# Gate tiles moved between the memory's short tiles, the memory's norm four slots sooner, and slots that begin on half of the weights' rows

### What does this kernel compute?

```
h = rms_norm(x, norm_w);  proj = h @ w_in          # a_u, a_v, a_z, ..., m_q, m_z, g
y_a = gelu(a_u) * mixed(gelu(a_v)) * silu(a_z)
kv = rms_norm(mem, mem_norm_w) @ m_w_kv;  mk, mv = split(kv)
mq = rms_norm(m_q per head of 128);  mk = rms_norm(mk per head of 128)
y_m = softmax(mq mk^T / sqrt(128)) mv * silu(m_z)
```

### What was edited?

Three things. The order of the tiles of the middle run: three `a_z` tiles (13 to 15 before) now stand between the `mv` tiles, and each `mq` tile stands between two short ones. The memory's norm starts in slot 18 instead of 22, two of its steps stand earlier within their slot, and its first transposes also wait for the modulation. In every `Dense` run a tile's first slot now waits for the first half of its weights, and for the second half in front of its thirteenth matmul.

```diff
             if slot.h == 0:
-                pe.wait_ge(self.w.low, 2 * slot.n + 2)
+                pe.wait_ge(self.w.low, 2 * slot.n + 1)
...
             product(pe, out, lhs, rhs, range(KT // 2))
+            if slot.h == 0:
+                pe.wait_ge(self.w.low, 2 * slot.n + 2)
             for work in self.beside:
                 work.tensor_mid(pe, s)
...
+            if t == 0:
+                pe.wait_ge(*self.needs)
             pe.wait_ge(self.scaled, t + 1)
...
-                              halved=range(16, 29))
+                              halved=range(13, 29))
...
+        late, self.tiles = self.tiles[13:16], self.tiles[0:13]
...
-                       tokens=MEM, **on(3 if j else 0)) for j in range(4)]
+                       tokens=MEM, **on(3)) for j in range(4)]
...
-        self.tiles += [mvs[0], mqs[0], mvs[1], mks[0], mqs[1], mvs[2], mks[1], mqs[2], mvs[3], mks[2], mqs[3], mks[3]]
+        for small, tile in zip(mvs + mks, late + mqs):
+            self.tiles += [small, tile]
+        self.tiles.append(mks[3])
...
-        mem = MemNorm(core, 22, A["mem"].rearrange("b (t p) d -> (b t) p d", p=P), self.col("mem_norm_w"), memT,
+        mem = MemNorm(core, 18, (modulation.final, 2), A["mem"].rearrange("b (t p) d -> (b t) p d", p=P), self.col("mem_norm_w"), memT,
```

More of the change, by code:

```diff
@@ L1281, with __init__ @@
 class MemNorm(Beside):
-    def __init__(self, core, first, src, gain, memT, ident, eps, room, stat):
+    def __init__(self, core, first, needs, src, gain, memT, ident, eps, room, stat):
         self.core, self.first, self.src, self.gain, self.ident, self.eps = core, first, src, gain, ident, eps
+        self.needs = needs
         self.memT, self.x, self.whole = memT, room[:, 0, :], room[:, 1, :]
@@ L1312, in scalar, with scalar_early @@
                            scale=1.0 / D).then_inc(self.rooted, 1)
+    def scalar_early(self, act, s):
         t = self.at(s, 3)
@@ L1332, in vector, with vector_early @@
                               self.gain.unsqueeze(2).to_broadcast([P, KT, P]), ALU.mult).then_inc(self.moved, 1)
+    def vector_early(self, dve, s):
         t = self.at(s, 3)
```

### What did one profiled run look like?

One profiled execution on the slowest core, in us unless ns is written; L12 is line 12 of the kernel. 1 busy time (PEld: TensorE's weight loads), 2 busy tenths in 40 slices (PEclk: granted clock), 3 DMA queues, 4 the chain that ended last, 5 costly groups with the idle time before them and its releaser, 6 DMA issues.

```text
span 1789.0 us, 22514 instructions
## 1 busy us (share of the span) xinstructions
PE 1738.0 (97%) x8828; PEld 1409.9 (79%) x8828; DVE 915.5 (51%) x1522; ACT 653.2 (37%) x1221; POOL 246.0 (14%) x412
## 2 busy tenths in 40 slices
PE   6999999999998999999999999999999999999998
PEld 4788887788887788778888788888887777777787
DVE  5148868655235754573233322368152455657764
ACT  5133338512234432662212211233313353444731
POOL 3012210188701100000000000282000000000000
PEclk8999999999999999999999999999999999999999
DMA  4121110336332210211111211242613111011033
GB/s 143 48 77 36 47 36 2 120 111 181 97 109 71 72 36 24 77 36 39 54 53 55 67 42 50 68 147 83 150 48 98 36 36 31 18 36 48 30 136 106
DMA packets 148276, 123.10 MB, mean 69 GB/s; under 512 B 10555, under 2 KB 133802, under 8 KB 147498
## 3 DMA queue, kind: packets, MB, share of 16 engines
q1 hardware_dynamic: 148170, 121.65, 22.5%
HBM read 108.37 MB, written 13.26 MB: 68 GB/s over the span
## 4 chain that ended last, share of the span: by engine, by line
PE 51%; DVE 3%; DMA 2%; ACT 1%; issue 1%; SPq 0%; DVEq 0%; ACTq 0%
PE psum L81 35%; PE psum L264 8%; PE psum L2630 2%; PE psum L2661 2%; PE psum L2644 1%; PE psum L1647 1%; DMA w_raw<-w_in 1%; DVE h2T L2267 0%; PE psum L921 0%; DMA ssm_U<-u_scratch 0%; PE psum L907 0%; PE psum L2426 0%; PE psum L2447 0%; PE psum L896 0%; ACT w_parts L196 0%
## 5 line engine op out<-in xcount | busy, mean ns | idle before, releaser
L81 PE MATMUL psum<-hT,w_parts 128*128 128x512 f32 x3360 | 798.3, 395 | 19.2 <-DVE hT L691 7.9
L81 PEld LDWEIGHTS psum<-hT,w_parts 128*128 128x128 f32 x3360 | 631.5, 189 | 156.8 <-issue 16.6
L207 DVE TENSOR_TENSOR w_parts<-w_raw,w_parts 128x1024 fp32r<-128x1024 f32 x91 | 115.0, 1263 | 394.5 <-ACT w_parts L196 394.4
L81 PE MATMUL psum<-h2T,w_parts 128*128 128x512 f32 x1248 | 297.1, 394 | 0.0
L81 PEld LDWEIGHTS psum<-h2T,w_parts 128*128 128x128 f32 x1248 | 231.0, 188 | 48.2 <-issue 1.5
L1441 ACT ACTIVATE gate<-psum,cols 128x512 f32<-128x512 f32 x48 | 33.0, 688 | 284.9 <-PE psum L81 284.9
L81 PE MATMUL psum<-y_high,wp_parts 128*128 128x512 f32 x384 | 129.0, 396 | 0.4 <-DVE ya_low L1499 0.3
L196 ACT CAST w_parts<-w_raw 128x1024 fp32r<-128x1024 f32 x91 | 94.7, 1041 | 32.2 <-DMA w_raw<-w_in 27.3
L81 PEld LDWEIGHTS psum<-y_high,wp_parts 128*128 128x128 f32 x384 | 72.1, 188 | 19.1 <-DVE wp_parts L1489 1.7
L264 PE MATMUL psum<-w_parts,y_parts 128*128 128x512 f32 x360 | 82.6, 391 | 0.6 <-DVE w_parts L257 0.6
L389 DVE RECIPROCAL x<-x 128x512 f32<-128x512 f32 x24 | 80.2, 3343 | 0.0
(11 more groups left out here) (374 smaller groups left out, 2283.9 us busy)
## 6 DMA issues: line engine op xcount, KB each, us to landing
w_raw<-w_in SPq DMA_DIRECT2D x188, 256.0 KB, 3.4
middle_a<-ada_w SPq DMA_DIRECT2D x32, 384.0 KB, 3.7
w_raw<-w_out SPq DMA_DIRECT2D x16, 512.0 KB, 4.0
qkT<-x SPq DMA_DIRECT2D x8, 512.0 KB, 8.5
w_raw<-m_w_kv SPq DMA_DIRECT2D x16, 256.0 KB, 3.2
base<-x SPq DMA_DIRECT2D x8, 512.0 KB, 4.3
x_kept<-x_ring SPq DMA_DIRECT2D x8, 512.0 KB, 2.7
base<-x_kept SPq DMA_DIRECT2D x8, 512.0 KB, 3.6
```

The costliest lines, as they stand in the source:

```text
L81: last = pe.matmul(out, lhs(a, k), rhs(b, k), start=(k == 0 and n == 0), stop=(k == depth - 1 and n == 2))
L207: dve.tensor_tensor(self.parts[:, u, LO, :, :], self.raw[:, :, :], self.parts[:, u, HI, :, :].bitcast(F32), ALU.subtract).then_inc(self.lo ...
```

### What were the times without the change?

| | |
|---|---|
| median of 3 runs | 1791.22 us (1789.07 to 1792.32) |
| profiled execution, its own time | 1790.78 us |
| its span | 1789.0 us |
| PE busy | 1738.0 us, 97% |
| DVE, ACT, POOL busy | 51%, 37%, 14% |
| granted clock of TensorE, mean | 0.994 |

### What happened to the run time?

Slower: a run takes 0.57% more time than it did.

The changed kernel takes 1800.88 us, the median of four runs (1798.0 to 1803.36), the kernel before 1791.28 us (four runs, 1789.07 to 1792.32). The ratio is 1.0057 with a 95% interval of 1.0045 to 1.0069: slower, by 9.6 us between the medians and by 8 to 12 us by the interval. The profiled execution took 1799.74 us, its span is 1798.0 us (1789.0 before), and its mean granted clock is 0.991 (0.994 before). So 9.0 us of span have to be found.

The account below looks back on a forecast made before the run. PE, busy 97% of the span, bounds the kernel, so only waits and clock can move: 1790.8 - 7.2 (weights) - 1.6 (today's dip) + 13.5 (bank 1) + 5.0 (dips) = 1800.5 us, range 1794.5 to 1804.

Parts of the forecast that it names:

- Weight waits, 7.2 us gone: PE's seven waits for the low part of split weights in the changed stretch all go, 7.2 us.
- Bank 1, 3 x 4.5 = 13.5 us: At mq1, mq2, mq3 PE waits 4.5 us each; bank 1 free 8.02 us after T, a query tile's second slot's end.
- Bank 2 just free: At a query tile's second slot, bank 2 is free at T + 13.27, PE there about T + 13.9: no wait.
- Dips, 3 x 1.65 = 5.0 us: Behind each of the three 4.5 us gaps PE's clock drops, costing 1.65 us each, 5.0 us; bounds 0 and 7.8.
- the upper bound taken from the gap of 6.77 us: Largest clock loss allowed behind each new gap: 2.6 us, 7.8 us for all three.
- The rival without dips (0.20): The bank waits come at the three query tiles but the clock stays up: 1795.9 us, chance 0.20.
- Today's dip, 1.6 us gone: The clock loss behind the old 2.18 us gap ahead of a query tile goes with that gap, 1.6 us.
- The wait of 0.41 us for L333 stays: At mq0, PE still waits 0.41 us for the gate's product that gives bank 1 back.
- The memory's norm costs nothing: Four slots sooner, the memory's norm is still split in time for its tile, with 1.1 us in hand.
- Waits in mid-stream cost nothing: The new wait ahead of the thirteenth matmul in 104 tiles costs nothing, at most 0.01 us each, 1 us.
- Bank 1 back in time (0.06): DVE does reciprocal and product ahead of the weight split, so no bank 1 wait: 1782.4 us, chance 0.06.
- the 0.4 us that the half rows save at the first a_v tile: Waiting on only half of the rows takes the last 0.4 us of weight wait away at the first a_v tile.

Follow-up runs that it names:

- norms first: The changed kernel, with DVE doing the previous slot's reciprocal and product ahead of the split of the next weights in the middle run: 1783.74 us.
- filled gap: The changed kernel with 14 extra matmuls, whose result nobody reads, ahead of the bank 1 wait at mq1, mq2 and mq3: 1798.77 us.
- one bank moved: The changed kernel with mq1's first slot in bank 3 instead of bank 1: 1800.47 us.
- New order, other bank first: The changed kernel with DVE's norms ahead of the weight split, sums behind the twelfth matmul, and query tiles in banks 2 and 1: 1779.57 us.
- without half rows: The changed kernel with the wait for all rows at a tile's start and none ahead of the thirteenth matmul: 1803.24 us.
- two banks moved: The changed kernel with mq1 in banks 3 and 7 instead of 1 and 2: 1787.42 us.
- only the norm sooner: The kernel before, with only the memory's norm four slots sooner: 1790.93 us.
- only half rows: The kernel before, with only the half row waits of the change: 1787.37 us, ratio 0.9974.
- old order with norms first and sums in mid slot: The kernel before in its own tile order, plus half row waits, DVE's norms ahead of the split, and sums behind the twelfth matmul: 1790.7 us.
- norms first, sums in mid slot: The changed kernel with DVE's norms ahead of the weight split and the sums behind the twelfth instead of the eighteenth matmul: 1780.38 us.

### Why was the prediction right?

**Predicted 1800.5, measured 1800.88.** The mechanism and the sizes were right; that the two numbers agree within 0.4 us is in part luck. The four executions lie between 1798.0 and 1803.36, the dips came out 0.6 us larger and attention's first scores wait 0.7 us more, which was not reckoned; against that the waits that went were worth more than their rows say. By its steps:

- *Weight waits, 7.2 us gone:* right, all seven.
- *Bank 1, 3 x 4.5 = 13.5 us:* 13.6 us. The chain came out within a hundredth of a microsecond, bank 1 free at T + 8.01 against T + 8.02. It held because DVE's program order, and not the root, sets the release, which norms first then showed.
- *Bank 2 just free:* free at T + 13.26, no wait. The dip, which this step left out, made PE later still. The filled gap has no dip and shows the case as it was reckoned: bank 2 free at 571.76, PE there at about 572.4, 0.6 us in hand. In one bank moved, where mq1 starts without its gap, the wait for bank 2 is 3.9 us.
- *Dips, 3 x 1.65 = 5.0 us:* 1.45, 2.59 and 1.55, 5.6 in all; the second is as large as the upper bound taken from the gap of 6.77 us. The filled gap shows that they are the gaps' doing. The rival without dips (0.20) is out.
- *Today's dip, 1.6 us gone:* right, though in other executions it stands behind the other gap or none, so it is no fixed sum.
- *The wait of 0.41 us for L333 stays:* right, at mq0. New order, other bank first takes it away.
- *The memory's norm costs nothing:* right in its own run, 0.9995, and no wait at the first mv tile. DVE ended the memory's split at 500.22 us and that tile began at 501.56: 1.3 us in hand, 1.1 forecast.
- *Waits in mid-stream cost nothing:* the changed kernel's 48 matmuls with one slot border take 11.07 us at 504.37 and again at 518.07, (11.07 - 0.39) / 47 = 0.227 us each, as before; and without the waits the kernel was not faster. The rule of the Trainium skill (TensorE: Matmul & The Clock Gate, Step-by-step: what each phase is for) that weights are pulled ahead of the matmuls in flight is not broken by a wait that is true when PE comes to it.
- *Bank 1 back in time (0.06):* it needed DVE to do the norm first. The order did not do it; made to, the kernel takes 1783.74 us, and the rival's price was 1782.4.

**A small term was missed,** for the first a_v tile: the 0.4 us that the half rows save at the first a_v tile are given back. Attention's first scores wait for the last L391 of mk3, which DVE ends 15.9 us behind mk3's start in both kernels (631.04 - 615.19 = 15.85 before, 639.82 - 623.89 = 15.93 after). The wait there grows from 0.64 to 1.35 us. Where the release is fixed, work that comes sooner only waits longer.

### What carries over to other kernels?

Ask of each bank not only when its result could be read but what stands ahead of the reader in its engine's program: here the input was ready 0.5 us ahead of T and the release came at T + 8, because a step that waits for something else stood first. Work that covers such a release by chance, here a second short tile, is taken away without a sign in the diff; read the release time from the trace before taking out its cover. A new order of tiles and the order of steps on the engine that serves them belong together: beside the kernel with half rows alone, each alone cost time, and both together saved it.

### What did the runs show of the hardware?

- **Granted clock behind a gap.** All nine gaps of 4.5 us in the changed kernel, its repeat and the kernel without half rows were followed by slow matmuls, 1.45 to 2.74 us lost each (18 matmuls in 5.83 to 7.12 us instead of 4.38), and so were the four of 3.89 to 4.55 us with one or two banks moved (5.94 to 6.62 us). Gaps of about 2 to 3 us are uncertain: the dip stood behind the first in the kernel before, behind the second in only the norm sooner, behind none in only half rows, with the same 2.17 to 2.18 us of gap; in the old order with norms first and sums in mid slot, 2.80 and 1.87 us had one and 2.75 us had none. So the length of such a gap alone does not tell. Gaps of 0.7 to 1.3 us in front of query tiles had none.
- **DVE and POOL side by side.** The pair of L203 takes 1.28 us, but 1.70 us in norms first, sums in mid slot, where it began at 564.16 while POOL's L360 ran:

```profile
563.41 1.30 POOL L360 TENSOR_TENSOR sq_parts<-roots,sq_parts 128x512 fp32r<-128x512 f32 x1 [5.56 <-ACT sq_parts L353]
```

  The first of the two took 1098 ns, the second 678, as each of a pair takes without L360 beside it. The Trainium skill (SBUF — State Buffer, Who interferes with whom) says that a DVE instruction with two SBUF inputs contends with a GpSimd instruction that reads SBUF, and that the later one is blocked; these rows agree: L360 ends at 564.71, 0.55 us behind the start of the first. The split at a query tile's end, 1.97 us, agrees too: in the kernel before L360 runs from 574.64 to 575.93 us, and of the two that begin at 575.11 the first takes 1368 ns and the second 680.
- **The price of a reciprocal.** L389 takes 3.34 us for 128x512, L203 0.68 us for the same shape. It is 3.3 of the 4.1 us that a norm holds DVE.
